# Softmax work ahead of the backward roots, and a projection fed in closed pieces

## What was changed

Two orders are changed. On ScalarE the four softmax exponentials come ahead of the four backward square roots, and on VectorE all row maxima and normalisations come ahead of the first backward recurrence. In the LX projection the last 1 MB input piece and the second 1 MB weight piece are sent as two halves each, inputs and weights alternating; the high part of unit 1 is made in two halves; TensorE runs the high-part products of units 1 and 2 ahead of their low-part products; and the scalings of the conv's inputs move one place ahead. The input piece and the weight piece semaphores are merged to match.

```diff
-X_PIECES = ((0, 1), (1, 1), (2, 2), (4, 4))
-W_PIECES = ((0, 512), (512, 512), (1024, 1024))
+X_PIECES = ((0, 1), (1, 1), (2, 2), (4, 2), (6, 2))
+
+W_PIECES = ((0, 0, 512), (0, 512, 512), (0, 1024, 1024), (3, 0, 1024), (3, 1024, 1024))
...
-            for i in range(3):
+            for i in range(5):
                 load_x(i)
-                at, n = W_PIECES[i]
-                sync.dma_start(raw_slot(0)[:, at:at + n], (wp0, wp1, wp2)[i]).then_inc((*first_in, raw_in[0])[i], 16)
-            load_x(3)
-            load(3)
+                l, at, n = W_PIECES[i]
+                sync.dma_start(raw_slot(l)[:, at:at + n], (wp0, wp1, wp2, wp3, wp4)[i]).then_inc(w_in[i], 16)
...
+            def w_high(u, at, n, piece, done):
+
+                act.wait_ge(w_in[piece], 16)
+                nc.scalar.activation(w_part(u, 0)[:, at:at + n], unit_raw(u)[:, at:at + n], ACT.Copy).then_inc(done, 1)
...
             x_hi(2)
             x_hi(3)
-            hi_next(1)
-            for k in range(4, KD):
-                x_hi(k)
-            hi_next(2)
+            for i in range(2):
+                w_high(1, 512 * i, 512, 2, (first_half, w_half)[i])
+            x_hi(4)
+            x_hi(5)
+            w_high(2, 0, 1024, 3, w_half)
+            x_hi(6)
+            x_hi(7)
+            w_high(3, 0, 1024, 4, w_half)
...
             gate_tanh(0)
-            for pair in range(NB, 2 * NB):
-                roots(pair)
-
             for r in range(NT):
                 act.wait_ge(nb_ready, r + 1)
                 nc.scalar.activation(prob[:, r, :], ps[:, B_SC[r], :], ACT.Exp, bias=stat(NBIAS + r), scale=stat(FROW),
                                      accum_out=stat(PSUM_E + r)).then_inc(e_ready, 1)
+            for pair in range(NB, 2 * NB):
+                roots(pair)
...
             x_split(2)
             x_split(3)
+            w_low(1, 0)
+            w_low(1, 1)
+            state[0] = 2
+            x_split(4)
+            x_split(5)
             lo_next(1)
-            for k in range(4, KD):
-                x_split(k)
-            lo_next(2)
+            x_split(6)
+            x_split(7)
+            lo_next(1)
...
             scaled(0)
             scaled(1)
+            scaled(2)
             conv(0)
-            scaled(2)
+            scaled(3)
             conv(1)
-            scaled(3)
             conv(2)
             conv(3)
...
             gated_input(7)
-            for r in range(NT - 1):
+            for r in range(NT):
                 row_max(r)
-            recurrence(4)
-            row_max(NT - 1)
             normed(0)
             normed(1)
             normed(2)
             normed(3)
+            recurrence(4)
             recurrence(5)
...
+            for u in range(2):
+                for i in range(2):
+                    pe.wait_ge(x_high, 2 * u + i + 1)
+                    pe.wait_ge((first_half, w_half)[i], u + 1)
+                    for n in range(NB):
+                        lru_in_by(lx[u], i, n, 0, 0, start=not u and not i)
+                    pe.wait_ge(x_ready, 2 * u + i + 1)
+                    for n in range(NB):
+                        lru_in_by(lx[u], i, n, 0, 1)
+                    if not u:
+                        pe.wait_ge((first_ready, w_ready)[i], u + 1)
+                        for n in range(NB):
+                            ins = lru_in_by(lx[u], i, n, 1, 0)
+                if u:
+                    for i in range(2):
+                        pe.wait_ge((first_ready, w_ready)[i], u + 1)
+                        for n in range(NB):
+                            ins = lru_in_by(lx[u], i, n, 1, 0)
+                used(ins, lx[u])
...
-            ready(lx[1])
-            for i in range(2):
-                pe.wait_ge(x_ready, 3 + i)
-                for n in range(NB):
-                    ins = lru_in(lx[1], i, n)
-            used(ins, lx[1])
+            pe.wait_ge(w_half, 3)
+            pe.wait_ge(x_ready, 6)
+            for i in range(2):
+                for x in range(2):
+                    for n in range(NB):
+                        lru_in_by(lx[2], i, n, 0, x)
             for u in lx[2:]:
                 ready(u)
             pe.wait_ge(x_ready, KD)
             for n in range(NB):
-                for u in lx[2:]:
-                    for i in range(2):
-                        ins = lru_in(u, i, n, stop=u == lx[3] and i == 1)
-                        if n == NB - 1 and i == 1 and u == lx[2]:
-                            used(ins, u)
+                for i in range(2):
+                    ins = lru_in_by(lx[2], i, n, 1, 0)
+                if n == NB - 1:
+                    used(ins, lx[2])
+                for i in range(2):
+                    ins = lru_in(lx[3], i, n, stop=i == 1)
                 if n < NB - 1:
                     ins.then_inc(lx_done, 1)
                 if n == 1:
```

More of the change, by code:

```diff
@@ L126, with build @@
 W_COUNT = [len([i for i in range(u + 1) if W_SLOT[i] == W_SLOT[u]]) for u in range(len(UNITS))]
-def build(nc, wts, w_kv, wp0, wp1, wp2, xp0, xp1, xp2, xp3, w_gate, w_small, prm_d, cst_d, gf_d, out):
+def build(nc, wts, w_kv, wp0, wp1, wp2, wp3, wp4, xp0, xp1, xp2, xp3, xp4, w_gate, w_small, prm_d, cst_d, gf_d, out):
     with ExitStack() as ctx:
@@ L235, in build @@
         x_in = [sem(f"x_in{i}") for i in range(len(X_PIECES))]
-        first_in = [sem(f"first_in{i}") for i in range(2)]
-        last_in = [sem(f"last_in{i}") for i in range(2)]
+        w_in = [sem("w_in0"), sem("w_in1"), raw_in[SLOT[0]], sem("w_in3"), raw_in[SLOT[3]]]
         first_half, first_ready = sem("first_half"), sem("first_ready")
@@ L402, in load @@
                         cols = slice(1024 * i, 1024 * i + 1024)
-                        sync.dma_start(raw_slot(l)[:, cols], wts[l, :, cols]).then_inc(last_in[i], 16)
+                        sync.dma_start(raw_slot(l)[:, cols], wts[l, :, cols]).then_inc(w_in[i], 16)
                     return
@@ L412, in load_x @@
                 sync.dma_start(raw_slot(l)[:, 512 * (k % 4):512 * (k % 4 + n)].rearrange("p (k n) -> p k n", k=n),
-                               (xp0, xp1, xp2, xp3)[i]).then_inc(x_in[i], 16)
+                               (xp0, xp1, xp2, xp3, xp4)[i]).then_inc(x_in[i], 16)
             sync.dma_start(prm[:, :], prm_d).then_inc(prm_in, 16)
-            for i in range(3):
+            for i in range(5):
                 load_x(i)
-                at, n = W_PIECES[i]
-                sync.dma_start(raw_slot(0)[:, at:at + n], (wp0, wp1, wp2)[i]).then_inc((*first_in, raw_in[0])[i], 16)
-            load_x(3)
-            load(3)
+                l, at, n = W_PIECES[i]
+                sync.dma_start(raw_slot(l)[:, at:at + n], (wp0, wp1, wp2, wp3, wp4)[i]).then_inc(w_in[i], 16)
             sync.dma_start(cst[:, :], cst_d).then_inc(cst_in, 16)
@@ L461, in _ @@
             for i in range(2):
-                for p in ((0, 1, 2), (3,))[i]:
+                for p in ((0, 1, 2), (3, 4))[i]:
                     pool.wait_ge(x_in[p], 16)
@@ L551, in _ @@
                 x_hi(i)
[L552 to L556, removed]
+                w_high(0, 512 * i, 512, i, (first_half, w_half)[i])
             x_hi(2)
             x_hi(3)
-            hi_next(1)
-            for k in range(4, KD):
-                x_hi(k)
-            hi_next(2)
+            for i in range(2):
[6 more added lines that the diff above has]
+            w_high(3, 0, 1024, 4, w_half)
             act.wait_ge(sp_step, 1)
@@ L565, in _ @@
             for i in range(4):
-                act.wait_ge(x_in[(1, 2, 3, 3)[i]], 16)
+                act.wait_ge(x_in[i + 1], 16)
                 nc.scalar.activation(sq[:, 2 * i:2 * i + 2, :].rearrange("p k n -> p (k n)"),
@@ L745, in _, with w_low @@
             link(nc.vector.tensor_tensor(spw[:, 0, :], lam, nlam, ALU.min))
+            def w_low(u, i):
+                dve.wait_ge((first_half, w_half)[i], u + 1)
+                cols = slice(512 * i, 512 * i + 512)
+                nc.vector.tensor_tensor(w_part(u, 1)[:, cols], unit_raw(u)[:, cols], w_part(u, 0)[:, cols].bitcast(F32),
+                                        ALU.subtract).then_inc((first_ready, w_ready)[i], 1)
             for i in range(2):
                 x_split(i)
[L749 to L753, removed]
+                w_low(0, i)
             x_split(2)
             x_split(3)
+            w_low(1, 0)
[3 more added lines that the diff above has]
+            x_split(5)
             lo_next(1)
-            for k in range(4, KD):
-                x_split(k)
-            lo_next(2)
+            x_split(6)
+            x_split(7)
+            lo_next(1)
             for step, (i, k) in enumerate(((0, 2), (4, 6), (0, 4))):
@@ L1018, in _ @@
                 mm(ps[:, B_SS, 0:P], ones[:, :], ones[:, :], start=True, stop=True)
-            for i in range(2):
-                pe.wait_ge(x_high, i + 1)
-                pe.wait_ge((first_half, w_half)[i], 1)
-                for n in range(NB):
```

(18 more changed lines are left out.)

## The program it belongs to

```python
h = rmsnorm(x, norm1_g); proj = h @ w_in          # x: 512 x 1024, w_in: 1024 x 3488
q_a, kv_a, k_rope_raw, lru_x, lru_y, gate_logits = split(proj)
attn = mla_mixer(q_a, kv_a, k_rope_raw, ...) @ w_o_attn   # 8 heads, softmax over 512 keys
# recurrence, in both directions over the 512 tokens:
xc = conv4(lru_x)                                  # 4 taps along the tokens, 512 channels
r, i = sigmoid(xc @ w_r + b_r), sigmoid(xc @ w_i + b_i)
log_a = -8 * r * softplus(-lam); a = exp(log_a)
u = i * xc * sqrt(-expm1(2 * log_a))
h_fwd, h_bwd = scan(a[0], u[0]), scan(a[1], u[1], reverse=True)
rec = (gelu(lru_y) * (h_fwd + h_bwd)) @ w_o_lru
x = x + (sigmoid(g1) * attn + sigmoid(g2) * rec) @ w_out
h2 = rmsnorm(x, norm2_g)
x = x + (silu(h2 @ w_ffn_gate) * (h2 @ w_ffn_up)) @ w_ffn_down
return rmsnorm(x, final_g)
```

## Where the time went without the edit

| | |
|---|---|
| time, median of 3 runs | 203.76 us (203.39 to 205.01) |
| profiled execution: time, span of its slowest core | 203.68 us, 201.9 us |
| busy share of PE, DVE, ACT | 94%, 39%, 38% |
| mean granted TensorE clock, slowest core (all cores) | 0.883 (0.882 to 0.892) |
| bytes moved per core, mean rate | 62.60 MB, 310 GB/s |
| LX products up to the start of the latents | until 37.05 us |
| last 32 matmuls of the down projection (four 1 MB blocks) | 188.86 to 197.17 us |
| end of the last backward scan; the output product that needs it starts | 107.23 us; 111.61 us |

### Profiler output for the unedited kernel

The page is one execution under the profiler, slowest core; times in us unless marked ns, Lnnn a source line. Parts: engine busy times, 40 slices in busy tenths (PEclk is TensorE's granted clock), DMA queues, the critical chain, the costliest instruction groups (busy, mean ns, idle before and its releaser), DMA issues.

```text
span 201.9 us, 2412 instructions; the slowest of 8 cores (197.7 to 201.9 us)
## 1 busy us (share of the span) xinstructions
PE 190.2 (94%) x928; PEld 100.1 (50%) x928; DVE 77.9 (39%) x154; ACT 77.6 (38%) x134; POOL 27.0 (13%) x64
## 2 busy tenths in 40 slices
PE   8969699999999989998999999899999999999991
PEld 8948488995376343232963332233233334773320
DVE  1466757796120899459993120200101010011102
ACT  4347981327994997598512010103001000120001
POOL 6022002274701215001120000010000000000000
PEclk9999889988888988898889888998889888998889
DMA  4999999999999999999999999999999999999701
GB/s 90 288 306 312 338 333 337 341 331 341 336 344 341 328 360 333 346 346 331 338 323 339 346 329 336 342 315 296 351 357 323 354 336 339 346 338 322 228 11 52
DMA packets 9820, 62.60 MB, mean 310 GB/s; under 512 B 1232, under 2 KB 1360, under 8 KB 2768
## 3 DMA queue, kind: packets, MB, share of 16 engines
q1 hardware_dynamic: 9808, 62.44, 93.2%
HBM read 62.18 MB, written 0.26 MB: 309 GB/s over the span
## 4 chain that ended last, share of the span: by engine, by line
PE 74%; ACT 9%; DMA 7%; DVE 5%; SPq 2%; issue 1%; POOL 0%; DVEq 0%; ACTq 0%
PE ps L1244 21%; PE ps L1099 16%; PE ps L1263 11%; DMA raw<-in_wts 7%; PE ps L1009 6%; PE ps L1075 6%; PE ps L1085 5%; ACT lru L604 2%; PE ps L1196 2%; ACT lru L598 1%; PE ps L1215 1%; ACT L604 1%; PE ps L1111 1%; DVE w_lo L722 1%; SPq L412 1%
## 5 line engine op out<-in xcount | busy, mean ns | idle before, releaser
L1244 PE MATMUL ps<-late,mix 128*64 128x512 f32 (+2 forms) x144 | 22.0, 459 | 0.2 <-DVE mix L953 0.2
L1009 PE MATMUL ps<-x_hl,w_hi 128*128 128x512 f32 x64 | 20.2, 413 | 0.0
L1075 PE MATMUL ps<-xc,gw 128*128 128x512 f32 x32 | 17.4, 687 | 0.0
L705 ACT ACTIVATE s_buf<-ps,st 128x512 f32<-128x512 f32 (+1 forms) x3 | 2.0, 651 | 37.4 <-PE ps L1244 37.4
L1009 PE MATMUL ps<-x_hl,w_lo 128*128 128x512 f32 x32 | 12.4, 418 | 3.8 <-DVE w_lo L722 3.8
L1244 PEld LDWEIGHTS ps<-late,mix 128*64 128x64 f32 x144 | 9.9, 145 | 10.9 <-issue 9.4
L1009 PEld LDWEIGHTS ps<-x_hl,w_hi 128*128 128x128 f32 x64 | 12.7, 199 | 2.7
L1099 PE MATMUL ps<-late,xg 128*64 128x512 f32 x48 | 13.0, 685 | 0.0
L598 ACT ACTIVATE lru<-lru,dec 128x512 f32<-128x512 f32 x16 | 12.2, 818 | 0.0
L594 ACT ACTIVATE lru<-ps,hb 128x512 f32<-128x512 f32 x16 | 10.4, 691 | 2.7 <-PE ps L1075 2.7
L1099 PE MATMUL ps<-raw,xg 128*64 128x128 f32 (+2 forms) x80 | 10.8, 430 | 0.0
(11 more groups left out here) (204 smaller groups left out, 276.5 us busy)
## 6 DMA issues: line engine op xcount, KB each, us to landing
late<-in_wts SPq DMA_DIRECT2D x22, 1024.0 KB, 23.6
raw<-in_wts SPq DMA_DIRECT2D x18, 1024.0 KB, 20.8
lru<-in_wts SPq DMA_DIRECT2D x6, 1024.0 KB, 20.6
gw<-in_wts SPq DMA_DIRECT2D x2, 1024.0 KB, 24.0
xc<-in_wts SPq DMA_DIRECT2D x2, 1024.0 KB, 23.6
xs<-in_wts SPq DMA_DIRECT2D x2, 1024.0 KB, 25.6
small<-in_w_small SPq DMA_DIRECT2D x1, 1280.0 KB, 24.4
raw<-in_xp SPq DMA_DIRECT2D x1, 1024.0 KB, 11.6
```

Source lines behind the costliest of these rows:

```text
L1009: return mm(ps[:, n, :], unit(u, 2)[w][:, i, P * n:P * n + P], x_hl[:, k, x, :], start=start, stop=stop)
L1075: mm(ps[:, gate_bank(pair, part), :], gw[:, d, part, n, :], xc[:, n, :], start=True, stop=True).then_inc(gate_done, 1)
L1244: ins = mm(ps[OWN * side:OWN * side + OWN, bank, at:at + width], h2T[:, j // 2, j % 2, :], raw_slot(l)[:, col:col + width], start=not j, s ...
```

## On the chip

The edit saved 1.2% of the run time.

| | before | after |
|---|---|---|
| time, median (range), 6 runs each | 203.63 us (203.35 to 205.14) | 201.54 us (201.32 to 201.97) |
| ratio after to before | | 0.988, 95% interval 0.9848 to 0.9912 |
| span of the slowest core in the profile | 201.9 us (core 0) | 199.8 us (core 6) |
| granted TensorE clock, mean of the eight cores | 0.887 | 0.882 |
| start of the latents' products, median of the cores | 36.14 us | 34.14 us |

The medians are taken from each core's timeline. The changed kernel is 2.1 us faster. At the feed-forward stage TensorE is 3.1 us ahead by the medians. Core by core that lead is 1.5 to 5.1 us (core 0: 128.23 to 123.40 us), and at the end of the span it is -1.1 to 2.2 us (core 0: 201.9 to 199.7 us), so every core loses 1.9 to 3.3 us behind that point.

A forecast was written before the change was run, and what follows sets the result against it. The prediction took TensorE to set the time where the change acts: 203.76 us, minus 3.6 for the projection and 0.85 for the softmax, plus 1.0 for the clock, gives 200.3 us, range 198.7 to 202.9.

The forecast's parts named there:

- Direction and size: Whole kernel: falls from 203.76 to 200.3 us, range 198.7 to 202.9, chance 0.74 of faster by over 1%.
- Softmax: Softmax stage: exponentials start near 88.1 us without roots in front, transposes directly follow the gate products; 0.85 us saved.
- the nearly 4 us of slack: Last backward scan, after the softmax reorder: ends about 1 us later, within its slack of nearly 4 us.
- Projection: LX projection: high-part products fill TensorE's 3.8 us of waits for low weight parts; 3.6 us saved for following stages.
- squares that start 1 us earlier: LX projection: squares start about 1 us earlier, so TensorE asks for their sum near 26 us.
- such a wait of about 1 us: LX projection: TensorE waits about 1 us for the sum of squares, with unit 2's 16 high-part products behind it.
- Clock: TensorE's granted clock: falls to about 0.83 when TensorE is dense, taking back 1.0 us.
- Limits: Late weight stream: transfers run until about 190.1 us, TensorE's last block near 195.1; about 5 us gainable before it binds.
- The other side: Whole kernel: clock takes back nearly all, new waits eat the rest, 204.5 us; chances 0.20 within 1%, 0.06 slower.

## Review

### Why the prediction was right, and where its sum was not

Main cause: the change takes about 3 us off TensorE's path by filling its waits for the low parts of the projection's weights and for the first normalised probabilities. What of it reaches the end is limited by the stream of weights, which the change does not shorten. With 9.4 MB less to transfer, so that no block is waited for, the changed kernel took 182.81 us against 185.99 us: 3.2 us. With all transfers in place the two parts of the change, the softmax order and the projection order, each alone, took 201.50 and 201.73 us against 201.20 us for the kernel before, on a chip that granted 0.99 of the clock: nothing. With 2 MB less to transfer on that chip both kernels fell alike, to 195.51 and 195.88 us. The chip of the first comparison granted 0.88; there TensorE's path was the longer one (203.63 us, and seven of eight cores waited for no block), and the change brought it down to 201.54 us, with 3.0 us of waits for blocks on the slowest core. That the time met the level of the faster chips is in accord with a common floor; the changed kernel as a whole was not run on a fast-clock chip.

- *Direction and size: 200.3 us within 198.7 to 202.9, a gain.* Right: 201.54 us. Of the predicted 3.5 us, 2.1 came.
- *Softmax: 0.85 us, since the exponentials start at once and the copies still meet TensorE.* Right in mechanism. Between the start of the latents and that of the transposes the lead grew from 2.0 to 3.0 us, so 1.0 us; in the pair with 9.4 MB less it grew from 3.0 to 4.3 us, so 1.3 us, the whole of that wait at full clock. The predicted 0.85 us was the slowest core's wait; on the first chip this wait was 0.3 us on four cores and 0.9 to 1.1 us on the others. Of the nearly 4 us of slack between the last backward scan and the output product that needs it, 1.1 us remain: the gated recurrent output is ready at 104.96 us, the product that reads it starts at 106.03 us.
- *Projection: 3.6 us.* The term that failed is this one, in its size: 2.0 us came (36.14 to 34.14 us, medians; 1.9 us on core 0). It had three faults. First, it was read on core 0, where the two waits for the low parts were 3.8 us; on the seven other cores they were 1.9 to 3.0 us. Second, it rested on squares that start 1 us earlier, as fewer weight parts stand ahead of them on ScalarE. On core 6 the squares started at 20.58 us, against 20.49 before: by alternating inputs and weights the last input piece came to land at 18.25 us instead of about 15.6, and its high parts were put exactly where the weight part had been saved. Third, the sum of squares, ready at 27.8 us, became what TensorE meets next: in the changed kernel with 9.4 MB less it waits 0.8 to 1.8 us for it on seven of eight cores. The prediction named such a wait of about 1 us and still counted nearly the whole 3.8 us as saved. Among cores whose clock never fell in the projection the lead is 1.8 us in the pair with 9.4 MB less (35.11 to 33.35 us) and in the pair with 2 MB less (35.14 to 33.39 us), so about this is what the new order brings apart from the clock.
- *Clock: 1.0 us given back.* Seen, but not as one number. In the stage of the filled gaps the granted clock became even: 0.81 on all eight cores from 15 to 30 us. Before, it differed from core to core; core 6 had more, as its windows before and after the change show:

```profile
18.00:21.00 3.00, 2.25 (x10) 1.50 (x8) 2.59 (x4) 2.70 (x5) 0.00 (x0) 1.00 1.00 354
21.00:24.00 3.00, 1.96 (x9) 1.64 (x10) 2.17 (x2) 3.00 (x4) 0.00 (x0) 1.00 1.02 333
24.00:27.00 3.00, 3.00 (x15) 2.47 (x14) 2.45 (x2) 3.00 (x6) 0.00 (x0) 0.97 1.01 328
```

```profile
18.00:21.00 3.00, 3.00 (x13) 2.46 (x13) 1.93 (x3) 2.72 (x5) 1.43 (x2) 0.81 0.96 340
21.00:24.00 3.00, 3.00 (x13) 2.51 (x12) 2.06 (x2) 3.00 (x4) 0.00 (x0) 0.81 1.02 347
24.00:27.00 3.00, 3.00 (x14) 2.47 (x12) 2.39 (x2) 3.00 (x6) 0.00 (x0) 0.81 1.03 334
```

  Before, the stretch from 18 to 27 us ran at 0.97 to 1.0 there, with 1.8 us of idle TensorE in it. After, it ran at 0.81 without idle time: 0.81 of 2.4 GHz, between the two levels of 1.2 and 2.4 GHz. On core 0, the slowest before the change, the second wait left TensorE busy for 1.62 of 3 us, and this window followed, near the lower level:

```profile
24.00:27.00 3.00, 3.00 (x8) 2.30 (x8) 2.23 (x3) 3.00 (x5) 0.00 (x0) 0.53 1.05 353
```

  Such a fall (0.51 to 0.54) stands on cores 0, 1, 3 and 7 before the change and on none after it. So filling a gap gives back a fall of the clock on some cores and loses a full clock on others; from 15 to 33 us the mean over the cores went from 0.86 to 0.83. The 1.6 us that the projection missed are not this: where the clock stayed full the lead was 1.8 us as well. In the feed-forward stage the clock took most of the rest on cores 2 and 3 (on core 3 0.81 from 160 to 180 us, against 0.88). Over the whole span and all cores it fell only from 0.887 to 0.882, while on core 6 it rose in that stage, so it is not shown that the change caused the shift there. The Trainium skill, "TensorE: Matmul & The Clock Gate", section "Seeing it yourself", names a third state of 13/16 that a current limiter holds for a whole die once three of its cores run dense matmuls. The level agrees (0.8125 against the 0.81 of these rows); the later chips, with eight cores on the same work at 0.97 to 1.0, do not, nor do these cores hold it (1.00 on all eight from 33 to 39 us, with TensorE busy throughout), and there the measurement decides.
- *Limits: about 5 us can be gained before the stream binds.* This was too wide. The prediction took the stream's end from slices of 5 us and looked at the last block alone. The block before that one landed at 191.40 us on core 6, and TensorE, about 3 us earlier, waited for that one and three before it (0.2 to 1.4 us each). Core 4 had waited 1.1 us for one before the change, which the slowest core's own rows did not tell.
- *The other side: 204.5 us, if clock and new waits eat all.* Both takers exist. Behind the start of the feed-forward stage they took 1.9 to 3.3 us on each core, of leads of 1.5 to 5.1 us there: on cores 2 and 3 without a wait for a block, at a lower clock, and on cores 4 to 7 almost all as waits for blocks (1.7 to 3.0 us more than before). On cores 2 and 6 this was more than the lead, and they ended 1.1 and 0.9 us later than before. The time still fell since the slowest core, 0, had gained the most but one, 4.8 us, and kept 2.2.

The stream itself: PE's waits end as blocks land, and from 40 to 188 us the cores of both kernels moved 333 to 337 GB/s each. The Trainium skill, "HBM Reference", section "Specifications (TRN2)", gives an effective 358 GB/s per core when both cores of a pair stream; the traces stand 6 to 7% below it.

### What to carry to other kernels

Where two resources are both near full, a saving on one is worth only its lead over the other. Take that lead from every core and from each late block's landing, not from the slowest core or a coarse bandwidth row, and compare a core with itself: a median of cores at one point and the slowest core at another showed a loss of 1 us here, where the cores one by one lost 1.9 to 3.3 us. Cut part of the transfers to half on both kernels of a pair, until no block is waited for: this lays the compute path bare in one comparison (2 MB were too few here, 9.4 MB were enough). Read the granted clock behind each wait too, as the price of a wait can be more than its length. Before a reorder is counted, ask what its other pieces push back: here closing the weight pieces moved the last input piece from 15.6 to 18.25 us and left the next dependency, the sum of squares, where it was.

### What the runs showed of the hardware

The granted clock differed between the first comparison and the later ones for the same kernel: 0.86 to 0.91 on the cores of the first chip, 0.97 to 1.0 on those of the experiments. The limiting resource changed with it, from TensorE to the stream, and the kernel before took 203.63 against 201.20 and 201.14 us. A change that brought 1.2% on the one is worth nothing measurable, part by part, on the other.

A wait of TensorE can be followed by a fall of its clock to near the lower level. In the kernel before with 9.4 MB less, whose TensorE waited 2.8 to 4.5 us for the low parts, the clock fell to between 0.50 and 0.70 right behind the second wait on five of eight cores, and these started the latents at 36.4 to 37.5 us against 34.7 to 35.3 us on the three others. The length of the wait does not sort the two groups: a core with 2.8 us of waits fell and one with 3.3 us did not.
